# Expert up weights loaded, awaited and released in two halves of the contraction, with the last pair's queued behind the down weights of the pair ahead

### Which function is being tuned?

```python
p_group = softmax(xf @ wg + bg)
p_top, g_idx = top_k(p_group, 1)
sel = logits of the 8 experts of group g_idx
top_l, e_idx = top_k(sel, 2)
w = softmax(top_l) * p_top
gates = sum(one_hot(8 * g_idx + e_idx, 32) * w)
h = silu(xt @ w1[e]) * (xt @ w3[e])     # up weights: w1, w3, 1024 x 256 each
h = h * gates
y = sum over e of h @ w2[e]             # down weights: w2, 256 x 1024
```

### What was edited?

The two transfers of an expert's up weights become four: k = 0 to 3 of w1 and of w3 (part 0), then k = 4 to 7 (part 1), with a semaphore for each part. In memory a partition's row of one expert and one matrix is 8 KB contiguous, of one part 4 KB. `up` waits for part 0 of both experts ahead of k = 0 and for part 1 ahead of k = 4. A new semaphore counts the end of k = 3, and SyncE issues part 0 of pair q + 3 after it; part 1 follows the end of k = 7. In the last turn of SyncE's loop (q = 12) the down weights of pair 14 are issued ahead of the up weights of pair 15, where they came behind them.

```diff
--- before.py
+++ after.py
@@ -330,10 +330,11 @@
         s_turn = sem("pool_turns")
         s_xg = [sem(f"rows_gathered{i}") for i in range(2)]
         s_ys = sem("rows_scattered")
-        s_w13 = [sem(f"w13_in{i}") for i in range(NSLOT)]
+        s_w13 = [[sem(f"w13_{ab}_in{i}") for i in range(NSLOT)] for ab in "ab"]
         s_w2 = [sem(f"w2_in{i}") for i in range(NSLOT)]
         s_tw = sem("xg_transposed")
         s_xgt = sem("xgt_ready")
+        s_ha = sem("h_half_summed")
         s_hw = sem("h_written")
         s_silu = sem("silu_done")
         s_hg = sem("h_gated")
@@ -424,10 +425,13 @@
                     sp.dma_start(RB[:, 0:GROUPS], router_bg[0:1, :].to_broadcast([P, GROUPS])).then_inc(s_rt, 16)
                     sp.dma_start(RB[:, GROUPS:], router_be.rearrange("a g e -> a (g e)").to_broadcast([P, NE])).then_inc(s_rt, 16)
 
-            def load_w13(n):
+            def load_w13(n, part):
+
                 slot, e = n % NSLOT, expert(n)
-                for half, w in enumerate((exp_w1, exp_w3)):
-                    sp.dma_start(W13[slot][:, half, :, :], w[0, e].rearrange("(p k) f -> p k f", k=KD)).then_inc(s_w13[slot], 16)
+                ks = slice(KD // 2 * part, KD // 2 * (part + 1))
+                for two, w in enumerate((exp_w1, exp_w3)):
+                    sp.dma_start(W13[slot][:, two, ks, :],
+                                 w[0, e].rearrange("(p k) f -> p k f", k=KD)[:, ks, :]).then_inc(s_w13[part][slot], 16)
 
             def load_w2(n):
                 slot, e = n % NSLOT, expert(n)
@@ -441,7 +445,8 @@
                     sp.wait_ge(s_tail, 2)
                 if n == 4:
                     sp.wait_ge(s_opr, 2 * NT)
-                load_w13(n)
+                load_w13(n, 0)
+                load_w13(n, 1)
                 load_w2(n)
 
             sp.wait_ge(s_rnd, 1)
@@ -451,14 +456,24 @@
 
                     sp.wait_ge(s_yw, r * NE)
                     for n in range(NSLOT):
-                        load_w13(n)
+                        load_w13(n, 0)
+                        load_w13(n, 1)
                         load_w2(n)
                 for q in range(NPAIR - NSLOT // 2):
-
+                    last = q == NPAIR - NSLOT // 2 - 1
+
+                    if last:
+
+                        sp.wait_ge(s_yw, r * NE + 2 * q)
+                        for two in range(2):
+                            load_w2(2 * q - 2 + two + NSLOT)
+                    sp.wait_ge(s_ha, r * NE + 2 * q + 2)
+                    for two in range(2):
+                        load_w13(2 * q + two + NSLOT, 0)
                     sp.wait_ge(s_hw, r * NE + 2 * q + 2)
                     for two in range(2):
-                        load_w13(2 * q + two + NSLOT)
-                    if q > 0:
+                        load_w13(2 * q + two + NSLOT, 1)
+                    if q > 0 and not last:
                         sp.wait_ge(s_yw, r * NE + 2 * q)
                         for two in range(2):
                             load_w2(2 * q - 2 + two + NSLOT)
@@ -1566,14 +1581,17 @@
             def up(q, base, r):
 
                 pe.wait_ge(s_xgt, 2 * base + 2 * q + 3)
-                for n in (2 * q, 2 * q + 1):
-                    pe.wait_ge(s_w13[n % NSLOT], 32 * arrived(n, r))
                 for k in range(KD):
+                    if k % (KD // 2) == 0:
+                        for n in (2 * q, 2 * q + 1):
+                            pe.wait_ge(s_w13[k // (KD // 2)][n % NSLOT], 32 * arrived(n, r))
                     for two in range(2):
                         at = two * CAP
                         ins = pe.matmul(PS[2 + q % 2][at:at + CAP, :], XGT[q % 2][:, k, at:at + CAP],
                                         W13[(2 * q + two) % NSLOT][:, :, k, :], start=(k == 0), stop=(k == KD - 1),
                                         tile_position=(0, at), skip_group_check=True)
+                        if k == KD // 2 - 1:
+                            ins.then_inc(s_ha, 1)
                         if k == KD - 1:
                             ins.then_inc(s_hw, 1)
 
```

### Where does the old version spend its time?

How to read it: one execution, slowest core, us unless ns; L and a number is a source line. 1 busy time by engine, 2 the same in 40 slices (tenths; PEclk the granted TensorE clock), 3 DMA queues, 4 the chain that set the end, 5 groups by cost and what they waited for, 6 DMA issues and landing times.

```text
span 613.8 us, 6206 instructions
## 1 busy us (share of the span) xinstructions
PE 510.0 (83%) x2320; PEld 299.7 (49%) x2320; DVE 229.9 (37%) x519; ACT 142.6 (23%) x267; POOL 70.6 (11%) x95
## 2 busy tenths in 40 slices
PE   3999999999999997899953898999688877777600
PEld 3788888646888873354543333333333323332200
DVE  2274112296679766533382211122111001110158
ACT  7211124640435627121120000110000000000233
POOL 4100000010032021000001111112110011100114
PEclk9999999999999999999975799999998888887955
DMA  8503030313035144893084299999999999997173
GB/s 295 186 2 138 0 138 0 137 38 139 0 108 186 59 115 169 334 418 143 34 325 154 71 396 422 420 419 421 417 422 419 421 419 422 420 420 309 77 282 139
DMA packets 33158, 144.72 MB, mean 236 GB/s; under 512 B 6489, under 2 KB 6661, under 8 KB 20320
## 3 DMA queue, kind: packets, MB, share of 16 engines
q1 hardware_dynamic: 25560, 126.75, 51.6%
q0 software_dynamic: 6976, 15.44, 7.7%
q10 hardware_dynamic: 592, 2.13, 0.9%
HBM read 137.49 MB, written 15.10 MB: 249 GB/s over the span
## 4 chain that ended last, share of the span: by engine, by line
PE 21%; SPq 19%; DMA 12%; DVE 5%; issue 2%; ACT 1%; POOL 0%; DVEq 0%; POOLq 0%; ACTq 0%
SPq L430 13%; PE ps L1497 8%; PE ps L1574 6%; SPq L434 6%; DMA SLOT<-in_exp_w 5%; DMA XS<-xn_rows,SRCI 4%; PE ps L1598 2%; DMA WC<-expert_rows 2%; DVE X L1295 2%; PE ps L1536 1%; PE ps L1563 1%; DMA expert_rows<-VR,DSTI 1%; PE ps L1320 0%; PE ps L1616 0%; DVE SLOT L1305 0%
## 5 line engine op out<-in xcount | busy, mean ns | idle before, releaser
L1336 PE MATMUL ps<-XNT,WC 128*128 128x260 f32 x640 | 145.3, 387 | 1.2 <-PE ps L1336 0.6
L1336 PEld LDWEIGHTS ps<-XNT,WC 128*128 128x128 f32 x640 | 122.1, 192 | 23.6 <-issue 4.0
L1243 DVE TENSOR_TENSOR BDX<-ps,BDX 128x256 f32<-128x256 f32 x16 | 6.8, 425 | 143.5 <-ACT BDX L774 143.5
L1497 PE MATMUL ps<-WC,GY 128*128 128x512 f32 x128 | 57.1, 597 | 2.6 <-DVE GY L1132 2.1
L1574 PE MATMUL ps<-SLOT,XNT 128*64 128x512 f32 x192 | 50.2, 683 | 10.2 <-DMA SLOT<-in_exp_w 10.2
L1574 PE MATMUL ps<-WC,XNT 128*64 128x512 f32 x80 | 40.1, 660 | 10.6 <-DMA GY<-in_exp_w 10.6
L774 ACT ACTIVATE BDX<-ps 128x256 f32<-128x256 f32 x16 | 6.1, 383 | 179.5 <-PE ps L1574 179.5
L1574 PE MATMUL ps<-T,XNT 128*64 128x512 f32 x80 | 38.7, 641 | 6.7 <-DMA XRC<-in_exp_w 6.6
L1574 PE MATMUL ps<-GY,XNT 128*64 128x512 f32 x80 | 40.2, 661 | 0.0
L584 POOL DMA_INDIRECT expert_rows<-VR,DSTI x16 | 16.0, 1003 | 207.2 <-PE ps L1563 106.5
L1574 PE MATMUL ps<-XRC,XNT 128*64 128x512 f32 x80 | 38.8, 642 | 0.0
(11 more groups left out here) (271 smaller groups left out, 661.5 us busy)
## 6 DMA issues: line engine op xcount, KB each, us to landing
SLOT<-in_exp_w SPq DMA_DIRECT2D x36, 1024.0 KB, 25.7
WC<-in_exp_w SPq DMA_DIRECT2D x20, 1024.0 KB, 26.9
T<-in_exp_w SPq DMA_DIRECT2D x15, 1024.0 KB, 23.9
WC<-in_w_in SPq DMA_DIRECT2D x6, 2048.0 KB, 9.1
XRC<-in_exp_w SPq DMA_DIRECT2D x10, 1024.0 KB, 25.2
GY<-in_exp_w SPq DMA_DIRECT2D x10, 1024.0 KB, 25.9
XNT<-in_exp_w SPq DMA_DIRECT2D x5, 1024.0 KB, 30.0
WC<-in_w_out SPq DMA_DIRECT2D x2, 2048.0 KB, 7.8
```

Of the source, the lines that this page charges most:

```text
L1336: ins = pe.matmul(ps[:, 0:HALF], WC[:, j % 2, k, m * P:(m + 1) * P], XNT[:, k, hf * HALF:(hf + 1) * HALF], start=(k == 0), stop=(k == KD - 1))
L1497: ins = pe.matmul(ps[:, :], rows, weights, start=(j == 0), stop=(j == 2 * NH - 1), skip_group_check=True)
```

### What were the times without the change?

| | before |
|---|---|
| time, median of 3 runs | 613.34 us (612.79 to 618.93) |
| span of the profiled execution | 613.8 us |
| TensorE matmul busy | 510.0 us (83%) |
| VectorE busy | 229.9 us (37%) |
| ScalarE busy | 142.6 us (23%) |
| GpSimd busy | 70.6 us (11%) |
| queue of SyncE and the others of its kind (q1) | 126.75 MB in 25,560 packets |

### What was expected?

The prediction took the expert stage to be bound by its loads. Its terms summed as 613.3 - 3.8 (earlier start) + 1.5 (smaller packets) + 0 (tail) = 611.0 us, range 606.0 to 617.0.

### What happened to the run time?

Change in run time: +0.4%.

| | before | after |
|---|---|---|
| time, median of 20 runs each | 615.53 us (612.19 to 618.93) | 617.96 us (614.73 to 619.78) |
| ratio to before | 1 | 1.004 (95% interval 1.0025 to 1.0056) |
| span of the profiled execution | 613.8 us | 613.2 us |
| q1 queue | 25,560 packets, 126.75 MB | 34,776 packets, 126.76 MB |

The kernel became slower by 2.5 us by the ratio (2.4 by the medians), where 2.3 us faster was forecast. The three runs on which the forecast stood had a median of 613.34 us; the ratio compares 20 runs with 20. A second comparison of the same two kernels gave 1.0018 (0.9992 to 1.0045).

What follows compares the result with a forecast made beforehand.

Steps and rivals of the forecast that it cites:

- the stage is bound by its loads: Expert stage: at 500 to 520 us the queues move 420 GB/s, all of their time, and TensorE waits for that stream.
- The earlier start, 3.8 us: Start of the expert stage's weight stream: half of each slot released at its middle moves the whole stream 3.8 us sooner.
- Smaller packets, 1.5 us: Up weights over the loop's 54.5 MB: packets of 4 KB instead of 8 KB run at 415 GB/s, costing about 1.5 us.
- 348 GB/s: Strongest way to slower: a fit through this rate of 54 to 56 us gives 393 GB/s, 9 us more, ending at 618.5 us.
- The tail, 0 us: Last up product: second halves land 5 us later, it ends about 9.7 us after the first halves land; split's saving given back.

### Why was the prediction wrong?

The forecast was 611.0 us, 2.3 us faster; measured were 2.5 us slower (ratio 1.004, interval 1.0025 to 1.0056; 1.0018 in a second comparison). It added three terms: loads that start 3.8 us sooner, smaller packets that cost 1.5 us, and a tail that costs nothing because the new order of the last transfers gives back what the split wait saves. The first was about right. The second and the third were mis-sized, and both errors tell against the change.

**Main cause.** The change gains twice and pays twice. Its gains, the earlier start of the loads and the split wait at the end, are about eaten by the smaller rows of the transfers: rows of 4 KB alone, in the kernel before, cost 3.6 us (ratio 1.0059; 1.0057 with the number of transfers unchanged). So without the new order the change ran at 0.9987 of the kernel before (0.9961 to 1.0014), no clear difference. The new order of the last transfers then makes it slower: with it the ratio is 1.004, 3.3 us more (with an uncertainty of about 1.9 us). The new order alone, in the kernel before, made it 1.0106, 6.5 us.

**That the stage is bound by its loads: right.** From 360 to 540 us the queues had a share of about 1.0 in both kernels, and two megabytes put ahead of the last up weights in the kernel before showed in full in its time.

**The earlier start, 3.8 us: about right.** With the early release taken out of the change it ran at 1.0129 of the kernel before. The profiles put the release at 3.3 us, the timed runs at 5.5 us with an uncertainty of 2.5 us. Which is nearer is open.

**Smaller packets, 1.5 us: too small by more than half.** The forecast fitted a fixed cost for each packet between 420 GB/s for 8 KB rows and 406 GB/s for one stretch of 2 us with 2 KB rows, and took 415 GB/s for 4 KB. Steady loading with the up weights in 4 KB rows gave 412 GB/s, whether in two transfers or in four. A third of those bytes are down weights, still in 8 KB rows; if they kept 420, the 4 KB rows ran at an estimated 408 GB/s, and over the loop's 54.5 MB of up weights that is 3.8 us, next to the 3.6 measured. The stretch of 2 us could not stand for a rate: the neighbouring one had shown 348 GB/s, which by the same fit made 9 us.

**The tail, 0 us: its timing was right, its value was not.** As forecast, the second halves of the last pair's up weights land 5.5 us behind the first, and the up product ends about 9.3 us after it starts on the first halves, in both profiles of the change. But the 9.7 us for the whole product in the kernel before, with which this was compared, held a stretch at the low TensorE clock (1.2 GHz). In a second profile the same product of the kernel before ran at the full clock (2.4 GHz), in 7.09 us. So the change loses up to 2.2 us here in such executions. How often the kernel before runs this product at the full clock was not counted; of its two profiles one did, and with 4 KB rows alone the product took 9.79 and 8.78 us. And the new order takes more than the split gives: what the forecast held to cancel came to a cost, 0.8 us by the profiles below. By the timed runs it is larger: without the early release the change was 7.9 us slower than before (1.0129), of which the rows explain 3.6; the other 4.3 us, with an uncertainty of about 2.8, fall to the tail and to a slow start of the stream.

**The sum with measured terms.** From the end of the first up product to the start of the last down product, one profile to a figure:

| kernel | us | ratio of the whole time to before |
|---|---|---|
| before, two profiles | 225.7 and 223.4 | 1 |
| before with 4 KB rows, in four transfers and in two | 228.9 and 228.7 | 1.0059 and 1.0057 |
| before with the new order | 231.4 | 1.0106 |
| the change without the new order | 223.8 | 0.9987 |
| the change without the early release | 229.7 | 1.0129 |
| the change, two profiles | 226.4 and 226.1 | 1.004 and 1.0018 |

The mean of the change lies 1.7 us above the mean of before (226.25 and 224.55), between the 1.1 and 2.5 us of the two timed comparisons. The way from 224.5 to 226.2 us is 4.3 for the rows, less 3.4 for the early release, and 0.8 for what is left: the split wait, the new order, and a slow start of the stream that the change and its variants show (258 GB/s from 350 to 354 us at a DMA share of about 1.0, where the kernel before ran at 410 to 430 as soon as it loaded; an estimated loss of 1.7 us, its cause open). Without the new order that rest is a gain of 1.6 us (223.8 against 224.5 + 4.3 - 3.4 = 225.4), and the new order takes 2.4 us. No run split the wait alone, so its gain is known only by this difference. These are differences of single profiles, so they hold to about 2 us; the timed ratios carry the verdicts.

### What carries over to other kernels?

Where a stage is bound by its transfers, cutting them to release buffers sooner paid once, at the start, while the shorter rows were paid for in every byte that followed: compare the lead with the loss over the whole stream. At the end of such a stream the order of what is left counts: here it was better to load first what the longest chain of work needs, and to let weights that are used later land behind it. Before a duration of one profile goes into a sum, look at the granted clock of its stretch.

### What did the runs show of the hardware that was not expected?

With the up weights of the kernel before in transfers of 512 KB into 64 partitions, first the lower half and then the upper half, the stream loaded at 227 to 266 GB/s in the stretches of 20 us looked at, where the same weights in transfers into 128 partitions reached 420, at a DMA share of about 1.0 in both; the kernel took 755.44 us instead of 617.01. The Trainium skill, "SBUF — State Buffer", section "Door 1: The DMA port swizzle", says that partitions 0 to 63 reach only 8 of the 16 ports, and gives 196 GB/s for 1 MiB against 328 into 128 partitions. The trace agrees: here two thirds of the weight bytes went that way, and the rate fell to 0.54 to 0.63 of 420; if the other third kept 420, the transfers into 64 partitions ran at an estimated 185 to 225 GB/s. The same page's section "Can I just issue two DMAs to hit both halves?" says that it does not help to issue both halves, which this run bears out.

With two thirds of the bytes in rows of 4 KB the stream was slower than with all in rows of 8 KB by 1.9% (412 against 420 GB/s from 500 to 520 us), with transfers of 1 MB and of 512 KB alike; for the 4 KB rows by themselves that makes an estimated 408 GB/s, about 3% less.

After the same idle time of 3.42 us the same product of TensorE began at a granted clock of 1.2 GHz in one profile of the kernel before and at 2.4 GHz in the other: 9.68 and 7.09 us for the same work.
